# Two attention stages of a four-mixer kernel: one more step between two stages of each job pipeline

## What was changed

In the fourth mixer's list of steps the delay of stage 3 grows from 5 to 6, so the values' product of a job stands two steps behind its turn. In the third mixer's the delays of stages 2 and 3 grow by one, so the turn stands two steps behind the division, and the values' product two behind the turn as before. Each list is a step longer; what is computed, the buffers and the banks stay.

```diff
@@ -1880,8 +1880,8 @@
     def job_steps(count):
 
         steps = []
-        for step in range(count + 6):
-            now = [(s, step - 1 - d) for s, d in ((3, 5), (2, 4), (1, 3), (0, 1)) if 0 <= step - 1 - d < count]
+        for step in range(count + 7):
+            now = [(s, step - 1 - d) for s, d in ((3, 6), (2, 4), (1, 3), (0, 1)) if 0 <= step - 1 - d < count]
             query = 0 <= step < count
             steps += [now] + ([] if len(now) == 4 and query else [[]])
         return steps
@@ -2067,7 +2067,7 @@
         n = len(TAP_ORDER)
         return TAP_ORDER[n * (s - 1) // (SUM_SLOT - 1):n * s // (SUM_SLOT - 1)] if s else []
 
-    A_JOBS = [job for step in staggered(16, (0, 2, 3, 5)) for job in step]
+    A_JOBS = [job for step in staggered(16, (0, 2, 4, 6)) for job in step]
     JOB_SLOTS = range(9, 19)
 
     def jobs_in(s):
```

## The program it belongs to

```python
def mem_cross_attention(q, mem_n, w_mkv):
    ...
    s = jnp.einsum('bthd,bnhd->bhtn', q, k).astype(jnp.float32) * (HEAD_DIM_2 ** -0.5)
    p = jax.nn.softmax(s, axis=-1).astype(v.dtype)
    return jnp.einsum('bhtn,bnhd->bthd', p, v).reshape(B, T, MEM_WIDTH)
...
        # dsa_attention, for each block of 128 queries
        logits = jnp.einsum('bqhd,bqkd->bqhk', qb, kg).astype(jnp.float32) * scale
        logits = logits - slopes[None, None, :, None] * dist[:, :, None, :]
        logits = jnp.where(valid[:, :, None, :], logits, NEG)
        p = jax.nn.softmax(logits, axis=-1).astype(vg.dtype)
        return jnp.einsum('bqhk,bqkd->bqhd', p, vg)
```

## Where the time went without the edit

| | value |
|---|---|
| time, median of three | 2076.01 us |
| the profiled execution's own time | 2072.65 us |
| its span | 2071.2 us |
| TensorE matmuls busy | 2003.9 us (97%) |
| VectorE busy | 1176.7 us (57%) |
| ScalarE busy | 929.6 us (45%) |
| granted TensorE clock, mean | 0.997 of full speed |
| share of the chain that ended last: TensorE, VectorE, ScalarE | 81%, 12%, 6% |

### Profiler output for the unedited kernel

The page is one execution under the profiler, slowest core; times in us unless marked ns, Lnnn a source line. Parts: engine busy times, 40 slices in busy tenths (PEclk is TensorE's granted clock), DMA queues, the critical chain, the costliest instruction groups (busy, mean ns, idle before and its releaser), DMA issues.

```text
span 2071.2 us, 25475 instructions
## 1 busy us (share of the span) xinstructions
PE 2003.9 (97%) x10032; PEld 1663.2 (80%) x10032; DVE 1176.7 (57%) x2622; ACT 929.6 (45%) x1926; POOL 229.0 (11%) x185
## 2 busy tenths in 40 slices
PE   7999999999999999999999999999999999999998
PEld 7987788888887777788888888878767887877787
DVE  4526464433226677463444226998976638867744
ACT  5547454433124477453343223367744233356631
POOL 1001010000001000000000002576730100000000
PEclk9999999999999999999999999999999999999999
DMA  5420122223233222222222233222222222210131
GB/s 201 159 86 37 62 92 84 99 102 102 97 107 116 78 89 86 92 92 102 102 95 88 102 105 117 85 82 82 82 92 102 102 97 74 95 41 21 41 122 61
DMA packets 29511, 190.07 MB, mean 92 GB/s; under 512 B 3456, under 2 KB 3728, under 8 KB 8144
## 3 DMA queue, kind: packets, MB, share of 16 engines
q1 hardware_dynamic: 25696, 175.98, 24.5%
q0 software_dynamic: 2544, 10.37, 1.5%
q10 hardware_dynamic: 1152, 2.10, 0.3%
HBM read 184.24 MB, written 4.19 MB: 91 GB/s over the span
## 4 chain that ended last, share of the span: by engine, by line
PE 81%; DVE 12%; ACT 6%; issue 1%; DMA 0%; SPq 0%; DVEq 0%; ACTq 0%
PE bank L432 23%; PE bank L433 23%; PE bank L434 23%; DVE bank L2251 5%; PE bank L1913 2%; PE bank L1901 1%; PE bank L588 1%; ACT WH L375 1%; PE bank L1293 1%; DVE WL L399 1%; PE bank L1906 1%; PE bank L1800 1%; DVE WL L404 1%; PE bank L1391 1%; PE bank L1278 1%
## 5 line engine op out<-in xcount | busy, mean ns | idle before, releaser
L432 PE MATMUL bank<-XH,WH 128*128 128x512 f32 (+2 forms) x1504 | 587.8, 391 | 7.8 <-DVE WL L399 3.8
L434 PE MATMUL bank<-XH,WL 128*128 128x512 f32 (+2 forms) x1504 | 559.8, 372 | 0.0
L433 PE MATMUL bank<-XL,WH 128*128 128x512 f32 (+2 forms) x1504 | 559.3, 372 | 0.0
L432 PEld LDWEIGHTS bank<-XH,WH 128*128 128x128 f32 (+1 forms) x1504 | 281.9, 187 | 68.9 <-issue 14.2
L433 PEld LDWEIGHTS bank<-XL,WH 128*128 128x128 f32 (+1 forms) x1504 | 282.0, 188 | 53.1 <-issue 6.0
L434 PEld LDWEIGHTS bank<-XH,WL 128*128 128x128 f32 (+1 forms) x1504 | 281.5, 187 | 50.3
L404 DVE TENSOR_TENSOR WL<-RAW,WH 128x2048 fp32r<-128x2048 f32 x60 | 137.5, 2291 | 285.6 <-ACT WH L378 285.6
L378 ACT ACTIVATE WH<-RAW 128x2048 fp32r<-128x2048 f32 x81 | 154.8, 1911 | 265.4 <-PE bank L434 265.4
L399 DVE SCALAR_TENSOR_TENSOR WL<-RAW,cols,WH 128x256 fp32r<-128x256 f32 (+2 forms) x456 | 201.5, 511 | 80.7 <-ACT WH L375 80.6
L375 ACT ACTIVATE WH<-RAW,cols 128x256 fp32r<-128x256 f32 (+2 forms) x456 | 200.8, 522 | 41.4 <-PE bank L434 34.0
L2251 DVE SCALAR_TENSOR_TENSOR bank<-conv_in,cols,bank 128x512 f32<-128x512 f32 x290 | 198.1, 747 | 1.1
(11 more groups left out here) (324 smaller groups left out, 3091.4 us busy)
## 6 DMA issues: line engine op xcount, KB each, us to landing
RAW<-weights SPq DMA_DIRECT2D x164, 1024.0 KB, 4.8
row_a<-rows POOLq DMA_DIRECT2D x6, 512.0 KB, 4.8
x_res<-x SPq DMA_DIRECT2D x4, 512.0 KB, 10.8
kv<-mem_park POOLq DMA_DIRECT2D x2, 1024.0 KB, 5.1
out<-x_res ACTq DMA_DIRECT2D x8, 256.0 KB, 2.1
mem_tok<-mem SPq DMA_DIRECT2D x1, 1024.0 KB, 6.9
mem_tok<-mem POOLq DMA_DIRECT2D x1, 1024.0 KB, 5.2
mem_park<-m_keys POOLq DMA_DIRECT2D x2, 512.0 KB, 2.9
```

The costliest lines, as they stand in the source:

```text
L432: pe.matmul(ps, ah, bh, start=first, stop=False)
L433: pe.matmul(ps, ah, bl, start=False, stop=False)
L434: return pe.matmul(ps, al, bh, start=False, stop=last)
```

## On the chip

Change in run time: -0.38%.

The kernel with the change took 2068.55 us (median of 8, 2064.36 to 2071.07) where before took 2076.2 us beside it (median of 8, 2074.7 to 2080.69): ratio 0.9962, interval 0.9953 to 0.9971. Measured once more beside the kernel before it took 2065.89 us against 2076.16: ratio 0.9943, interval 0.9930 to 0.9957. The runs of either kernel spread over 6 us, the longer ones at a lower mean TensorE clock (in the profiled executions it fell mostly ahead of the changed stages); at the same mean clock (0.996) before takes 2074.7 to 2076.1 us and the change 2064.4 to 2065.9 us, so the change itself is worth about 10 us.

What follows compares the result with a forecast made beforehand. The prediction took TensorE to bound the kernel, with one wait left to gain in the fourth mixer. From 2076.0 us it took 8 us for that mixer and 0 for the third: 2068 us, range 2062 to 2075.

Steps and rivals of the forecast that it cites:

- The bound and the wait: Fourth mixer: TensorE bounds, 160.35 of 170 us busy; the values' product waits for ScalarE's copy, weight loads 12.5 us, matmuls 7.3.
- I count two thirds of 12.5 us: 8 us: Fourth mixer: gain from two steps of distance, taken as two thirds of the weight loads' wait for the turn's copy.
- the third of 12.5 that the forecast held back: Fourth mixer: part of the weight loads' 12.5 us wait not counted as gain, since some waits return at scores or turn.
- 0.85 us of slack: Fourth mixer: values' products and turn now stand before the scores, 0.34 us per 128 keys, for 2.5 blocks on average.
- What comes back: Fourth mixer: ScalarE and VectorE, pushed by earlier TensorE, give some waits back at the scores or the turn's division wait.
- Third mixer, counted 0: Third mixer: the turn's bank is emptied by an exponential after the division, so distance removes perhaps 0.7 us; counted 0.
- The longer pipeline, counted 0: One more pipeline step: its products are interleaved with projections and their number stays, so nothing is added.

Runs made afterwards that it cites:

- fourth part alone: Only the fourth mixer's delay of stage 3 raised from 5 to 6, against the kernel before: 2064.96 us against 2075.56, ratio 0.9948; timed again 2066.36 against 2076.16.

## Review

### Why the prediction was right, and which term was too small

**Main cause.** In the fourth mixer each values' product came first in a step and needed ScalarE's copy of the turn issued one step earlier. ScalarE, which works through its queue in order, was often not there yet, and all products behind stood still with it. With the product two steps behind the turn the wait is gone: TensorE's matmuls waited 9.0 us for that copy before (7.3 us that the profile names, and 1.7 us that it puts down to nothing) and 0.0 us after, and the stretch from the first sparse score product to the last output product fell from 250.9 to 240.8 us. With the order of all instructions kept and each product reading the turned probabilities of the job before, the kernel took 2066.36 us against 2075.56; with the list of steps only made longer it took 2078.84. So it is the distance to the copy that pays; with the order kept the stretch took 241.6 us, so some 0.8 us go with the other interleaving with the projections.

**The bound and the wait: right.** The forecast read TensorE as the bound of that stage and the wait of the product for the copy as what was left to gain, and it took the weight loads' 12.5 us rather than the matmuls' 7.3 us as the size, since a matmul's shown duration covers part of the gap behind it. The measurement bears this out: the stretch lost 10.1 us, 8.4 us even without what went with the clock (below), while the idle time of its matmuls shrank only from 9.7 to 5.0 us.

**"I count two thirds of 12.5 us: 8 us": too small, about 10 was measured.** What the sum lacked is a term for the clock, though the forecast had read a mean of 0.99 for the stage. Behind the longest wait of before, 1.96 us at the product that starts at 1827.4 us, the granted clock had fallen, to 0.76 in one stretch of 5 us and 0.90 in the next, about 1.7 us of work by an estimate. In the profiles with the change, with its fourth part alone, and with the turned probabilities of the job before it stayed at 1.00 there. So 1.7 of the 10.1 us go with the clock, and what is left, 8.4 us, is near the forecast's 8.

The parts of the 8 us stand up less well than their sum. The weight loads of the product waited not 12.5 but 12.5 + 5.2 = 17.7 us, since the view puts three waits, up to 2.1 us long, down to nothing; 1.6 + 0.3 us stayed. At the turn 1.7 us became 2.3 + 1.8 + 1.7 + 0.2 = 6.0 us: 4.3 us came back, where the third of 12.5 that the forecast held back is 4.2. That leaves 11.5 us on the weight loads' rows against 8.4 us of time at full clock; so these rows count more than was lost. The matmuls' rows count less: 7.3 + 1.7 us before and 4.9 us after, 4.1 us net. The kernel that kept the order of all instructions shows the two sides in time itself, the clock's part included: 13.7 us won ahead of the values' products, 5.1 us given back ahead of the turns.

The forecast also gave the copy 0.85 us of slack before the scores of the same step need its bank, and that was too large. It took 0.34 us per 128 keys from busy times, but in the traces at full clock a product or a turn of 128 keys starts 0.11 us after the one before it, so 2.5 blocks give 2.5 x 0.22 = 0.55 us, an estimate. That is two thirds of what was counted, and less than the 0.6 us of an average wait.

**What the clock did, and what stays open.** With the third mixer's part alone, which leaves the wait in place, the clock fell again at the same product, to 0.83 and 0.82. With the longer list and the old distances the wait at that spot was only 0.98 us and the clock held there; it fell behind another wait for the copy, of 1.99 us, to 0.91 and 0.75 in two stretches of 5 us. So in all three orders of work that had a wait of 2 us in the fourth mixer the clock fell right behind it, and in the three whose longest matmul wait in this mixer was 1.2 us it did not fall there. But the length of a wait does not settle it. Before, the wait of 1.72 us at 1925.6 us left the clock at 1.00, and so did a wait of 2.2 us in the third mixer, both with the whole change and with the third mixer's part alone. What else has to be there is not shown.

The Trainium skill, "TensorE: Matmul & The Clock Gate", section "What's actually happening", says that the clock is granted by how busy TensorE has been recently. The row of before, with 3.04 us busy of 5 and a clock of 0.76, fits that; but a stretch of the execution after with 25.00 us busy of 25 (75 to 100 us) had a granted clock of 0.93, and there the rows do not show why.

**What comes back: right that something would, wrong in where.** The forecast expected the new limit at the scores, whose bank the copy of the turn empties, and also named the turn's wait for the division. No wait at the scores appeared. The matmul waits left in that mixer, 4.9 us, are nearly all at the turn: 3.1 us for the bank of the values' product of the step before, which ScalarE's copy of the output empties, and 1.5 us for reciprocal and division. The forecast missed that the turn, which stands ahead of the scores, takes from the same ring of four the bank that the values' product of the step before filled, so it meets its own wait first.

**Third mixer, counted 0: right.** Alone that part took 2076.63 us against 2075.56, ratio 1.0003, interval 0.9992 to 1.0013. The turn takes its bank from a ring of two, and the exponential of the step before, which empties it, is done by ScalarE after the division. Moving the division away removed its 0.7 us, the wait for an exponential went from 3.1 to 4.2 us, and a wait of 0.7 us for another turn's copy came up. All matmul waits from 1350 to 1500 us together are 5.2 us before and 4.9 us with the move, and the time is unchanged.

**The longer pipeline, counted 0: held for the change, but not by itself.** The list made longer with the old distances cost 3.3 us of medians (2.0 us in the stretch), and its products' matmuls waited 10.0 + 0.2 us instead of 7.3 + 1.7. With two steps of distance the other order no longer costs: keeping the order of before and removing the same wait took 241.6 us in the stretch, the longer list with the new distance 240.7 us.

**The time.** Predicted 2068 us, measured 2068.55 us and, the second time, 2065.89 us. That the first is so near is in part chance: the effect is 10 us rather than 8, and the first eight runs had more of the lower clock ahead of the changed stages.

### What to carry to other kernels

In a pipeline of jobs woven into long matmul work, look at which item comes first in TensorE's step and whether the engine that feeds it has had more than one step of its own queue to get there; one more step of distance cost nothing here, where the ring of buffers already had room for it. Moving a stage away from its producer pays only if that producer ends the wait last: where the bank comes free later, as in the third mixer, the move is worth nothing. Read a wait from the weight loads' rows and the matmuls' rows, each with the "issue" row of the same line, and take what comes back off: here they gave 11.5 and 4.1 us net, and 8.4 us were lost at full clock, so they bracket it. Time worked out from busy times of short matmuls is too long; use the interval between their starts. And look at the granted clock behind the longest gap: here one wait of 2 us was followed by a fall that cost almost as much again, though a wait of 2.2 us elsewhere was not.

### What the runs showed of the hardware that was not expected

In the eight profiled executions the same unchanged code took between 748.7 us and 756.3 us to reach the first score product of the second mixer. In the profile that came there last, seven stretches of 25 us up to 2050 us had a clock of 0.93, four of them ahead of 300 us; in the one that came there first there were two, none ahead of 750 us. The five of the last one ahead of 750 us come to 5 x 25 x 0.07 = 8.8 us by an estimate, against the 7.6 us between the two. That is about as much as the 6 us, or 0.3% of the time, over which the runs of one kernel spread, so a gain of this size is best read from a stretch that begins at a landmark behind the disturbed part: there it repeated to 0.1 us.
